# Prefix inputs token-major, contracted with tables of state powers over 128-token tiles on TensorE instead of a DRAM gather and a sum tree

### What is the reference?

```python
  h   = RMSNorm(x) * g_mix
  z   = h @ w_in     # columns [u_s5 | q | k | v | r | a_lowrank | gate_s5 | gate_gla]
  # S5: x_t = Abar x_(t-1) + Bbar u_t, y = Re(C x) + D*u, z5 = gelu(y), o5 = z5 * sigmoid(z5 @ w_s5_glu)
  # GLA: 4 heads, dk = 64, dv = 128, S_t = diag(alpha_t) S_(t-1) + k_t^T v_t, o_t = q_t S_t, norm, * silu(r)
  m = sigmoid(gate_s5) * (o5 @ w_s5_br) + sigmoid(gate_gla) * (o_gla @ w_gla_br)
  x = x + m @ w_out
  x = x + relu(RMSNorm(x) * g_ffn @ w_ff1) ** 2 @ w_ff2
  y = RMSNorm(x) * g_final
```

### Which lines change?

The prefix inputs `u` are computed token-major (tokens on the partitions, 512 channels in the columns), half the matmuls with twice the columns, and stay in SBUF; ScalarE scales them. A table `at` of the powers of the state matrix over 128 tokens is made by VectorE and turned by TensorE. Each 128-token tile of a group is contracted with it ("near" jobs for the last 8 tiles inside blocks 4 and 5, "far" jobs for the other 6 behind the blocks), VectorE multiplies the results by `b_fold` and sums over the channels, a matmul with `halves_sum` folds the halves, and four levels of `joined` combine the 14 tiles. Only the own tokens go through DRAM. The state inputs of the own tokens are made in three parts; the matmul for a broadcast of the norm is gone; `x_raw` has two buffers; the table `bt` is turned behind the blocks; all the low parts that GpSimd made are VectorE's; the mask copies `level_in` and the low parts stand between the steps of the scan.

```diff
-CPRE, COWN = TPRE // J, TOWN // J
-CALL = CPRE + COWN + 2
+COWN = TOWN // J
 CY = COWN + 1
-HALF_A = BT // J * 4
-HALF_B = CALL - HALF_A
 ND = J + 1
-TREE = 5
-SEGS = CPRE >> TREE
+TILES = TPRE // P
+SLOTS = 12
+SQUARINGS = 7
+NEAR = 8
+FAR = TILES - NEAR
+V_SIZE = 4
+V_JOBS = S5_GROUPS // V_SIZE
...
-POOL_FROM = CHUNK_OF["r", 3][0]
-
-_dve = [CHUNK_OF[_job][0] for _job in (("gs", 5), ("bg", 4), ("out", 3))]
-POOL_LOWS = [_x for _x in range(POOL_FROM, CHUNK_OF["out", 7][0] + 1) if _x not in _dve]
...
+E_PARTS = ((0, 14), (14, 28), (28, 32))
+SS_BLOCK = 5
+EXTRA = {3: [[("pt", 2 * x), ("pt", 2 * x + 1)] for x in range(4)],
+         4: [[("near", x)] for x in range(4)],
+         5: [[("near", 4)], [("near", 5)], [("near", 6)], [("near", 7), ("ss", 0)]],
+         6: [[("fold", 0)], [], [], []]}
 PRE_JOBS = []
-TABLES = {3: (0, 1, 2, 3), 4: (4, 5, 6, 7)}
-SS_BLOCK = 5
 for _i in range(BLOCKS):
-    PRE_JOBS += [("u", _i, m) for m in range(KS)]
-    PRE_JOBS += [("tp", n) for n in TABLES.get(_i, ())]
-    if _i == SS_BLOCK:
-        PRE_JOBS += [("ss", 0)]
+    _x = EXTRA.get(_i, [[], [], [], []])
+    PRE_JOBS += [*_x[0], *_x[1], ("u", _i, 0), *_x[2], ("u", _i, 1), *_x[3]]
+for _x in range(8):
+    PRE_JOBS += [("far", _x), ("pbt", _x)]
+PRE_JOBS += [("fold", 1)] + [("e", _x) for _x in range(len(E_PARTS))]
 PRE_AT = {job: n for n, job in enumerate(PRE_JOBS)}
...
-        x_raw, xr_raw = view(f["c"], 0, KT, BT), view(f["c"], KT * BT, 2, D_MODEL)
+        x_raw = [view(f["ub"], 16 * N * s, KT, BT) for s in range(2)]
+        u_tok = view(f["ue"], 0, SLOTS, S5_WIDTH)
...
-            both = [d.rearrange("m (a h) j c -> (m a) h j c", h=S5_GROUP) for d in u_dram]
-
-            def gather(place, src):
-                sp.dma_start(place, src.rearrange("g h c -> h g c")).then_inc(u_loaded, 16)
-            pre_is_done(sp, PRE_JOBS[-1])
-            for m in range(KS):
-                sp.wait_ge(u_stored[0][m], 16)
-            rest = HALF_B - COWN - 2
-            for j in range(J):
-                gather(u_pre[S5_GROUP * j:S5_GROUP * (j + 1), :, rest:CPRE], both[0][:, :, j, :])
             sp.wait_ge(u_pad, 1)
             for m in range(KS):
-                sp.wait_ge(read_sem(("u", m)), DENSE_AT["u", m] // DBANKS + 1)
-                sp.dma_start(u_dram[1][m], u_half[:, m, :, :]).then_inc(u_stored[1][m], 16)
-            for m in range(KS):
-                sp.wait_ge(u_stored[1][m], 16)
+                sp.wait_ge(read_sem(("u", m)), DENSE_USE["u", m] + 1)
+                sp.dma_start(u_dram[m], u_stage[:, m, :, :]).then_inc(u_stored, 16)
+            sp.wait_ge(ktlo_ready, BLOCKS)
+            sp.dma_start(c_raw, c_d).then_inc(c_landed, 16)
+            sp.wait_ge(u_stored, 16 * KS)
+            grouped = u_dram.rearrange("m (a h) j c -> (m a) h j c", h=S5_GROUP)
             for j in range(J):
+                sp.dma_start(u_own[S5_GROUP * j:S5_GROUP * (j + 1), :, :], grouped[:, :, j, :].rearrange("g h c -> h g c")
+                             ).then_inc(u_loaded, 16)
                 if j in (2, 4, 6):
                     load(RAWS + j // 2 - 1)
-                rows = slice(S5_GROUP * j, S5_GROUP * (j + 1))
-                gather(u_own[rows, :, :], both[1][:, :, j, rest:HALF_B])
-                gather(u_pre[rows, :, 0:rest], both[1][:, :, j, 0:rest])
...
-            def inputs(i, m):
-
-                xh, xl, job = x_hi[i % 2], x_lo[i % 2], ("u", i, m)
+            def inputs(i, q):
+
+                job, cols = ("u", i, q), slice(P * (1 - q), P * (2 - q))
                 pre_free(job)
                 for k in range(KT):
-                    if i == 0 and m == 0:
+                    if i == 0 and q == 0:
                         pe.wait_ge(uka_ready, k + 1)
-                    cols = slice(P * m, P * (m + 1))
-                    last = three(pre_out(job, BT), uka_hi[:, k, cols], uka_lo[:, k, cols], xh[:, k, :], xl[:, k, :],
-                                 k == 0, k == KT - 1)
+                    last = three(pre_out(job, S5_WIDTH), x_hi[i % 2][:, k, cols], x_lo[i % 2][:, k, cols], uka_hi[:, k, 0:S5_WIDTH],
+                                 uka_lo[:, k, 0:S5_WIDTH], k == 0, k == KT - 1)
                 last.then_inc(pre_done, 1)
+
+            def turned(job, source):
+
+                pre_free(job)
+                for t in range(2):
+                    for q in range(2):
+                        at = P * (2 * t + q)
+                        last = pe.transpose(pre_out(job, 512)[:, at:at + P], source(q, 2 * job[1] + t), ident[:, :])
+                last.then_inc(pre_done, 1)
+
+            def decayed(job, slots):
+
+                pre_free(job)
+                width = S5_GROUP * (slots.stop - slots.start)
+                for x in range(V_SIZE):
+                    g = V_SIZE * job[1] + x
+                    last = pe.matmul(pre_out(job, 512)[:, width * x:width * (x + 1)], at[:, g, :, :].rearrange("p q n -> p (q n)"),
+                                     u_tok[:, slots, S5_GROUP * g:S5_GROUP * (g + 1)], start=True, stop=True)
+                last.then_inc(pre_done, 1)
+
+            def fold(batch, tiles):
+
+                job = ("fold", batch)
+                pre_free(job)
+                pe.wait_ge(folded_ready, V_JOBS * (batch + 1))
+                by_parity = folded[:, :, :, 0:tiles].rearrange("p x (t two) n -> p x t two n", two=2)
+                for g in range(2):
+                    for x in range(2):
+                        out = ps[64 * g:64 * g + 64, 2 + PRE_AT[job] % 2, PAIRS * tiles * x:PAIRS * tiles * (x + 1)]
+                        last = pe.matmul(out, halves_sum[:, :], by_parity[:, x, :, g, :], start=True, stop=True)
+                last.then_inc(pre_done, 1)
...
+            def between(x):
+                if x == 0:
+                    pe.wait_ge(pb_ready, 1)
+                    bank, use = pre_bank(("u", BLOCKS - 1, 1))
+                    pe.wait_ge(pre_read[bank], use + 1)
+                decayed(("far", x), slice(6, SLOTS))
+                turned(("pbt", x), lambda q, t: pb[:, q, t, :])
+
             for m in range(KS):
+                between(m)
                 resident(("u", m), P * m, P)
             for m in range(2):
+                between(KS + m)
                 resident(("k", m), S5_WIDTH + P * m, P)
+            between(6)
             resident(("a", 0), UKA - RANK, RANK)
+            between(7)
             key_sums(BLOCKS - 1)
-            for m in range(2):
-                streamed(("q", m), h_hi, h_lo, KT)
+            streamed(("q", 0), h_hi, h_lo, KT)
+            fold(1, FAR)
...
+            pe.wait_ge(u_loaded, 16 * J)
+            for x, (a, z) in enumerate(E_PARTS):
+                if x < 2:
+                    pre_free(("e", x))
+                else:
+                    pe.wait_ge(e_ready, 1)
+                for g in range(a, z):
+                    n = COWN + 2
+                    last = pe.matmul(pre_out(("e", x), 512)[:, n * (g - a):n * (g - a + 1)], bt[:, g, :, :].rearrange("p q n -> p (q n)"),
+                                     u_own[:, g, :], start=True, stop=True)
+                last.then_inc(pre_done, 1)
...
-            pe.wait_ge(u_loaded, 16 * 3 * J)
             pe.wait_ge(vt_read, 4)
-            for g in range(S5_GROUPS):
-                if g >= 4:
-                    pe.wait_ge(e_read, g - 3)
-                lhs = bt[:, g, :, :].rearrange("p q n -> p (q n)")
-                n = COWN + 2
-                pe.matmul(ps[:, 3 + g % 4, 0:n], lhs, u_own[:, g, :], start=True, stop=True)
-                pe.matmul(ps[:, 3 + g % 4, n:CALL], lhs, u_pre[:, g, :], start=True, stop=True).then_inc(e_done, 1)
...
-            for g in range(S5_GROUPS):
-                act.wait_ge(e_done, g + 1)
-                for q in range(2):
-                    last = copy(e_all[64 * (g % 2):64 * (g % 2) + 64, q, g // 2, :], ps[64 * q:64 * q + 64, 3 + g % 4, 0:CALL])
-                last.then_inc(e_read, 1)
+            for x, (a, z) in enumerate(E_PARTS):
+                pre_is_done(act, ("e", x))
+                src = pre_out(("e", x), 512)[:, 0:(z - a) * (COWN + 2)].rearrange("p (t two c) -> p t two c", two=2, c=COWN + 2)
+                for g in range(2):
+                    for q in range(2):
+                        last = copy(e_own[64 * g:64 * g + 64, q, a // 2:z // 2, :], src[64 * q:64 * q + 64, :, g, :])
+                last.then_inc(e_ready, 1)
...
+            def weighted(job, tiles):
+
+                pre_is_done(dve, job)
+                wide = [P, V_SIZE, tiles, S5_GROUP]
+                some = slice(V_SIZE * job[1], V_SIZE * (job[1] + 1))
+                src = pre_out(job, 512)[:, 0:V_SIZE * tiles * S5_GROUP].rearrange("p (g n h) -> p g n h", g=V_SIZE, n=tiles)
+                both = [prod[:, 512 * x:512 * x + V_SIZE * tiles * S5_GROUP].rearrange("p (g n h) -> p g n h", g=V_SIZE, n=tiles)
+                        for x in range(2)]
+                for x in range(2):
```

(143 more changed lines are left out.)

408 lines of the change are left out of this document (201 added, 207 removed).

### What does the profiler show before the change?

One profiled execution on the slowest core, in us unless ns is written; L12 is line 12 of the kernel. 1 busy time (PEld: TensorE's weight loads), 2 busy tenths in 40 slices (PEclk: granted clock), 3 DMA queues, 4 the chain that ended last, 5 costly groups with the idle time before them and its releaser, 6 DMA issues.

```text
span 738.2 us, 12362 instructions; the slowest of 8 cores (723.0 to 738.2 us)
## 1 busy us (share of the span) xinstructions
PE 657.5 (89%) x4898; PEld 627.9 (85%) x4898; DVE 454.4 (62%) x796; ACT 348.7 (47%) x637; POOL 184.0 (25%) x114
## 2 busy tenths in 40 slices
PE   3899789999999868966975889999999999999995
PEld 3799789989999867666865888898999999999995
DVE  6458658463640353999998930767777666654443
ACT  5663524546531337931260447644555555543431
POOL 0000000000200686189961613455540000000000
PEclk9899979999999979997876999788888888999998
DMA  8441231740129895001372401163665555556551
GB/s 242 153 115 44 72 115 38 250 115 19 40 88 125 181 137 174 1 28 29 58 122 87 142 30 58 62 230 123 184 191 159 163 165 171 165 179 198 173 173 59
DMA packets 45692, 89.60 MB, mean 121 GB/s; under 512 B 15633, under 2 KB 26818, under 8 KB 44610
## 3 DMA queue, kind: packets, MB, share of 16 engines
q1 hardware_dynamic: 45394, 88.25, 44.5%
q0 software_dynamic: 240, 0.56, 0.4%
HBM read 82.03 MB, written 5.59 MB: 119 GB/s over the span
## 4 chain that ended last, share of the span: by engine, by line
PE 53%; DVE 22%; DMA 8%; ACT 6%; SPq 5%; DVEq 3%; issue 2%; ACTq 0%
PE ps L583 16%; PE ps L585 15%; PE ps L584 15%; DVE f_ue L1334 7%; DMA f_c<-xpR 4%; ACT f_ue L962 3%; SPq L408 3%; DVE f_g L1334 3%; DVE step_tmp L1334 2%; DMA u_scratch_b<-f_ue 2%; DVE r_ub L1464 2%; DMA f_raw<-wpack 2%; DVE r_ue L1334 1%; PE ps L889 1%; PE ps L891 1%
## 5 line engine op out<-in xcount | busy, mean ns | idle before, releaser
L1334 DVE TENSOR_TENSOR r_w<-f_raw,r_w 128x1024 fp32r<-128x1024 f32 x76 | 97.0, 1280 | 97.6 <-ACT r_w L962 97.4
L962 ACT ACTIVATE r_w<-f_raw 128x1024 fp32r<-128x1024 f32 x108 | 113.2, 1051 | 69.1 <-PE ps L585 37.9
L584 PE MATMUL ps<-r_ub,r_w 128*128 128x260 f32 (+1 forms) x480 | 137.0, 285 | 0.0
L583 PE MATMUL ps<-r_h,r_w 128*128 128x260 f32 (+1 forms) x328 | 103.6, 316 | 24.6 <-DVE r_w L1334 23.0
L451 POOL TENSOR_TENSOR r_w<-f_raw,r_w 128x1024 fp32r<-128x1024 f32 x32 | 81.4, 2546 | 84.1 <-ACT r_w L962 83.9
L584 PE MATMUL ps<-r_h,r_w 128*128 128x260 f32 (+1 forms) x328 | 100.4, 306 | 0.0
L585 PE MATMUL ps<-r_h,r_w 128*128 128x260 f32 (+1 forms) x328 | 100.1, 305 | 0.0
L583 PE MATMUL ps<-r_c,r_w 128*128 128x260 f32 x320 | 97.3, 304 | 1.3 <-DVE r_c L1334 1.3
L584 PE MATMUL ps<-r_c,r_w 128*128 128x260 f32 x320 | 96.8, 302 | 0.0
L585 PE MATMUL ps<-r_c,r_w 128*128 128x260 f32 x320 | 96.8, 302 | 0.0
L584 PEld LDWEIGHTS ps<-r_ub,r_w 128*128 128x128 f32 x480 | 92.7, 193 | 0.3
(11 more groups left out here) (263 smaller groups left out, 1471.0 us busy)
## 6 DMA issues: line engine op xcount, KB each, us to landing
f_raw<-wpack SPq DMA_DIRECT2D x108, 512.0 KB, 4.1
f_c<-xpR SPq DMA_DIRECT2D x14, 512.0 KB, 6.1
f_c<-xpT SPq DMA_DIRECT2D x6, 1024.0 KB, 10.5
u_scratch_b<-f_ue SPq DMA_DIRECT2D x4, 520.0 KB, 12.6
f_ue<-wuka_d SPq DMA_DIRECT2D x8, 256.0 KB, 10.7
u_scratch_a<-f_ue SPq DMA_DIRECT2D x4, 512.0 KB, 11.6
f_ub<-u_scratch_a SPq DMA_DIRECT2D x8, 256.0 KB, 13.7
f_ub<-u_scratch_b SPq DMA_DIRECT2D x8, 192.0 KB, 9.8
```

Source lines behind the costliest of these rows:

```text
L583: pe.matmul(out, ah, bh, start=first, stop=False, skip_group_check=shared)
L584: pe.matmul(out, ah, bl, start=False, stop=False, skip_group_check=shared)
L962: return act.activation(out, src, ACT.Copy, **kw)
L1334: return dve.tensor_tensor(out, a, b, op)
```

### What were the times without the change?

| | |
|---|---|
| time, median of 3 runs | 734.96 us (732.51 to 736.14) |
| profiled execution: its own time | 739.99 us |
| its span on the slowest core (core 6); all cores | 738.2 us; 723.0 to 738.2 us |
| TensorE busy | 657.5 us, 89% |
| VectorE busy | 454.4 us, 62% |
| ScalarE busy | 348.7 us, 47% |
| GpSimd busy | 184.0 us, 25% |
| HBM | 82.03 MB read, 5.59 MB written |
| chain that ended last | PE 53%, DVE 22%, DMA 8%, ACT 6% |

### Did it help?

Change in run time: +3.2%.

| | before | after |
|---|---|---|
| time, median of 4 runs, first measurement | 735.55 us (732.51 to 746.62) | 759.64 us (753.01 to 774.31) |
| ratio, 95% interval | | 1.0319 (1.0214 to 1.0423) |
| the same two kernels again, second session, medians of 17 and 6 runs | 737.47 us (729.51 to 771.15) | 740.79 us (737.25 to 752.61) |
| ratio, 95% interval | | 1.0111 (1.0041 to 1.0182) |
| medians behind the ratios, first; second session | 735.0; 732.7 us | 755.5; 739.4 us |

The account below looks back on a forecast made before the run. TensorE was taken to bound the prefix blocks and everything after 440 us, with ScalarE's evictions, then VectorE, limiting between; 43 to 58 us off there, about 8 us given back, gave 693 us, range 672 to 716.

Parts of the forecast that it names:

- The prefix blocks stay within 5 us: In the seven prefix blocks, which TensorE bounds, the time was to change by at most 5 us.
- the 17.7 us of scalings that go away: VectorE's 28 scalings, 17.7 us in all, go away; set against eight near reductions of about 2.7 us in blocks 4 and 5.
- 43 to 58 us off: In the middle, scanned states reach TensorE at 368 to 383 us instead of about 426, saving 43 to 58 us.
- some 1,200 instructions of 0.12 to 0.13 us: TensorE's work from 219 us on, before the scanned states, was to end near 370 us.
- VectorE would cost about 8 us late in the kernel: At 500 to 520 us VectorE, busy 16.00 of 20, gets about 5 us more; about 8 us given back.
- TensorE's own work is near even: Over the change, TensorE's own amount of work was to stay about the same.
- The strongest way to the other side: VectorE, in order, falls behind with 41 us of splits, 22 us of far sums: about 745 us; slower: 0.07.

### Why was the prediction wrong?

It said 693 us, 42 us faster. Measured were 759.64 us, and 739.4 us in a session with the clock intact, 1.1% above the kernel before (732.7 there).

The main cause: the contraction of the eight near tiles (the last 8 of the prefix's 14 tiles of 128 tokens) was put between prefix blocks in which TensorE had no time to spare, and it cost what the tree's removal brought. With the tree taken out and nothing put in its place the old kernel took 703.9 us, 28.8 us less than its 732.7. With the near jobs taken out the new kernel took 707.9 us, 31.5 us less than its 739.4 (by the ratios 29 and 30 us). The splits (the low parts of the weights), moved from GpSimd to VectorE, cost another 5 us. By the ratios these three make up about 7 us (30 and 5.6, less 29) of the 8 that the kernel lost.

- "The prefix blocks stay within 5 us" is the step that failed. From the eviction of the first block's decay sums to that of the last block's, core 0 took 175.7 us before and 211.4 after, 35.7 more (by the median of the eight cores 176.4 and 208.2, 31.8 more). The prediction had set VectorE's time for the near sums against the 17.7 us of scalings that go away. But those 28 scalings are spread over all seven blocks. In the two blocks that got 20.5 us of near sums only eight stood, 5.1 us at 0.636 each. And it had not asked what TensorE waits for.
- The same span in the runs takes the 35.7 us apart. It was 200.3 us with the near matmuls but without VectorE's sums on them, so the sums are 11.1 us. It was 191.7 us with ScalarE instead of VectorE freeing the bank of those matmuls, so 8.6 us are a bank freed late, behind 15 us of input tables in VectorE's queue. It was 182.7 us without any near job, so 9.0 us are left with the near matmuls, of which 8 times 1.05 us are their time on TensorE. The last 7.0 us against the kernel before are no near job's, and are a balance: the first two blocks are 8.1 us shorter, the third, with the power table, is 12.0 longer, the last 7.4. The longest wait there, 5.5 us in the last block, was for VectorE's sum of squares of the own tokens, which was GpSimd's before, and two more of 3.4 and 2.9 us for the making and the eviction of the power table (`at`, the powers of the state matrix). The sizes hold for core 0; by the medians of the eight cores the four parts are 7.8, 7.0, 11.1 and 5.9 us. The times of these kernels, 739.4, 727.3, 719.6 and 707.9 us, put 12.1, 7.7 and 11.7 us on the first three.
- The Trainium skill (TensorE: Matmul & The Clock Gate, "Architectural detail: the array is 16× 32×32, not 1× 128×128") says that the queues of ScalarE and VectorE are strictly first in, first out. The trace agrees: where the near sums were replaced by one small copy that frees the bank, that copy of 0.16 us started at 156.26 us only, behind 3.25 us of low parts and the tables, while TensorE waited 5.7 us for it.
- "43 to 58 us off" in the middle was too much. The stretch from the last block to the states became 33.8 us shorter on core 0 (36.0 by the median of the cores), and the tree's removal by itself is worth 28.8. VectorE's side was read rightly: the scan no longer waits for a tree. TensorE's side was mis-sized. It was put at some 1,200 instructions of 0.12 to 0.13 us without a pause, ready near 370 us. With the tree left out of the old kernel it issued 1,168 in 177 us and read the states at 393.3 us on core 0. It was busy for 154.6 us of them, 0.13 each, near the price assumed; the other 22.4 us it stood idle, and those were in no term.
- That VectorE would cost about 8 us late in the kernel, as it takes over GpSimd's splits, was right in kind. From the first matmul on the states to the end core 0 took 300.0 us before and 310.5 after, and 299.2 with the splits given back to GpSimd. In the middle the splits on VectorE save 6 us of the 11, and that saving was not foreseen. With the splits given back the kernel took 734.4 us, 5.0 less than 739.4.
- "TensorE's own work is near even" holds for the inputs. 24 matmuls of 512 columns take 5.6 us and 48 of 256 columns 5.8 (core 0, from start to start), and with the wide ones cut in halves the kernel took 739.05 us against 739.4. It does not hold for the blocks as a whole. The 32 turns of the power table take the place of 32 of the other table, but the near matmuls come on top.
- The strongest way to the other side, given as 745 us, had VectorE fall behind with splits and far sums. The total came near it, in the main by another way: VectorE fell behind with tables and near sums inside the blocks. The splits' part is the 11 us behind the states.
- The clock was in no part of the prediction's sum. In the first measurement all eight cores had mean clocks of 0.871 to 0.913, and 16.1 us of its 755.5 are that. The same kernel, at 0.936 to 0.948 in the profiled execution, took 739.4. That the change brings the low clock on is not shown: the kernel before met it too, in single runs down to 0.803.

### What carries over to other kernels?

Before work is moved into a stretch, look at who is full there: TensorE was busy 27 to 29 us of each 27 to 30 us block before the change, and each job put in cost its own time, and a wait more. Where a result shares its bank with the main product, the engine that frees the bank must have nothing long ahead in its queue; otherwise a small job holds up the large one. And reckon what removal pays up to the next limit, by a run without the work, before working out what may be put in its place. When one kind of work is set against another, count only what stands in the same stretch.

### What did the runs show of the hardware?

A wait of TensorE costs more than itself. The block with the 5.7 us wait ran at a mean granted clock of 0.88, and 8.6 us of the blocks came back on core 0 when the bank was freed early. In the kernel after, first measurement, core 0, one can see how. Behind a wait of 6.79 us the granted clock is 0.50 (153.6 to 157 us), the level of 1.2 GHz, and the 512-column matmuls start 0.43 us apart. From 157 to 160 us it is 1.00, the level of 2.4 GHz, and they start 0.24 us apart.

```profile
153.68 0.80 PE L564 MATMUL ps<-r_w,r_ub 128*128 128x512 f32 x1 [6.79 <-DVE prod L1387]
154.28 0.63 PE L565 MATMUL ps<-r_w,r_ub 128*128 128x512 f32 x1
154.70 0.63 PE L566 MATMUL ps<-r_w,r_ub 128*128 128x512 f32 x1
...
157.38 0.40 PE L564 MATMUL ps<-r_w,r_ub 128*128 128x512 f32 x1
157.62 0.40 PE L565 MATMUL ps<-r_w,r_ub 128*128 128x512 f32 x1
```

The ratio of these two eight-core kernels was 1.032 in one session and 1.011 in another, and the mean clocks of the cores after the change (0.871 to 0.913, then 0.936 to 0.948 in the profiled executions) tell the difference. They are to be read before any theory is made.
